# Hybrid encoder layer on eight cores: samples ahead of the prompt, nine instead of seventeen Fourier units in the first stage

**Trace summary.** One profiled execution on the slowest core, in us unless ns is written; L12 is line 12 of the kernel. 1 busy time (PEld: TensorE's weight loads), 2 busy tenths in 40 slices (PEclk: granted clock), 3 DMA queues, 4 the chain that ended last, 5 costly groups with the idle time before them and its releaser, 6 DMA issues.

```text
span 4005.1 us, 103809 instructions; the slowest of 8 cores (3987.5 to 4005.1 us)
## 1 busy us (share of the span) xinstructions
PE 3909.4 (98%) x34545; PEld 2348.7 (59%) x35056; DVE 2445.8 (61%) x4461; ACT 1929.0 (48%) x3931; POOL 330.4 (8%) x602
## 2 busy tenths in 40 slices
PE   8998999999999999999999999999999999999998
PEld 5665565555655555555555555555555555555554
DVE  5555556666666666666666666666666666666665
ACT  5555544444444444444444444444444444444443
POOL 2221200000000000000000000000000000000000
PEclk9999999999999999999999999999999999999999
DMA  9999964444443544444443343343334433433432
GB/s 254 242 256 293 279 145 104 115 104 106 115 107 94 121 105 102 114 108 103 110 98 88 103 104 96 87 103 98 91 97 104 100 86 103 100 92 94 104 84 66
DMA packets 595005, 488.10 MB, mean 122 GB/s; under 512 B 458624, under 2 KB 528064, under 8 KB 585920
## 3 DMA queue, kind: packets, MB, share of 16 engines
q1 hardware_dynamic: 539968, 366.71, 38.1%
q0 software_dynamic: 31344, 82.67, 7.6%
q10 hardware_dynamic: 23184, 32.06, 2.3%
HBM read 291.90 MB, written 106.37 MB: 99 GB/s over the span
## 4 chain that ended last, share of the span: by engine, by line
PE 91%; DMA 3%; DVE 2%; ACT 2%; issue 2%; ACTq 0%; SPq 0%; DVEq 0%; POOL 0%; POOLq 0%
PE ps L876 43%; PE ps L882 11%; PE ps L939 11%; PE ps L911 10%; PE ps L408 3%; PE ps L398 3%; PE ps L1076 3%; PE ps L921 2%; DMA x<-xs 2%; DVE tr L1216 2%; ACT tr L1102 1%; PE ps L388 1%; PE ps L979 1%; PE ps L470 1%; DMA gd_p<-gs 1%
## 5 line engine op out<-in xcount | busy, mean ns | idle before, releaser
L876 PE MATMUL ps<-Win,hT 128*128 128x384 bf16 (+1 forms) x8831 | 1855.1, 355 | 16.0 <-issue 2.9
L876 PEld LDWEIGHTS ps<-Win,hT 128*128 128x128 bf16 x9216 | 860.3, 98 | 764.2 <-issue 4.1
L1216 DVE SCALAR_TENSOR_TENSOR tr<-tr,ps 128x512 f32<-128x512 f32 x512 | 352.2, 688 | 778.4 <-PE ps L911 671.9
L882 PE MATMUL ps<-hT,Win 128*128 128x128 bf16 x8192 | 521.0, 220 | 2.7 <-ACT Pn L1148 1.3
L882 PEld LDWEIGHTS ps<-hT,Win 128*128 128x128 bf16 x8192 | 481.9, 98 | 62.1 <-issue 3.1
L939 PE MATMUL ps<-Wo,mT 128*128 128x512 bf16 x2032 | 480.1, 379 | 0.0
L1102 ACT ACTIVATE tr<-ps 128x512 f32<-128x512 f32 x512 | 307.2, 600 | 146.8 <-PE ps L876 127.7
L1102 ACT ACTIVATE ta<-ps 128x512 f32<-128x512 f32 x256 | 153.1, 598 | 443.8 <-PE ps L876 288.1
L939 PEld LDWEIGHTS ps<-Wo,mT 128*128 128x128 bf16 x2032 | 198.8, 98 | 239.7
L1148 ACT ACTIVATE Pn<-ps 128x512 bf16<-128x512 f32 x512 | 260.0, 590 | 7.7 <-PE ps L921 7.7
L1216 DVE SCALAR_TENSOR_TENSOR ta<-ta,ps 128x512 f32<-128x512 f32 x256 | 174.8, 683 | 119.0 <-ACT ta L1102 118.9
(11 more groups left out here) (143 smaller groups left out, 4753.2 us busy)
## 6 DMA issues: line engine op xcount, KB each, us to landing
x<-xp SPq DMA_DIRECT2D x32, 1024.0 KB, 11.1
x<-xs SPq DMA_DIRECT2D x32, 1024.0 KB, 16.9
xl<-xp SPq DMA_DIRECT2D x64, 512.0 KB, 3.8
yp<-xl POOLq DMA_DIRECT2D x64, 512.0 KB, 3.4
xe<-xs SPq DMA_DIRECT2D x64, 512.0 KB, 3.7
xl<-xs SPq DMA_DIRECT2D x64, 512.0 KB, 3.8
ys<-xl POOLq DMA_DIRECT2D x63, 512.0 KB, 3.3
xe<-xp SPq DMA_DIRECT2D x60, 512.0 KB, 3.9
```

The source lines that it names most:

```text
L876: mm = pe.matmul(bk[bank][:, 0:n_], lhsT=h[:, k, :], rhs=Win[k][:, col:col + n_], start=(k == 0), stop=(k == 7))
L882: mm = pe.matmul(bk[bank][:, ch * 128:(ch + 1) * 128], lhsT=Win[k][:, col + ch * 128:col + (ch + 1) * 128], rhs=h[:, k, :], start=(k == 0) ...
L1216: dve.scalar_tensor_tensor(out=dst, in0=dst, scalar=1.0, in1=bk[BY], op0=ALU.add, op1=ALU.mult).then_inc(m_m, 1)
```

**Timings so far.**

| what | value |
|---|---|
| time, median of 3 runs | 4004.49 us (4002.28 to 4009.15) |
| the profiled execution's own time | 4006.64 us |
| span of the profiled core (core 2, the slowest) | 4005.1 us |
| spans of the eight cores | 3987.5 to 4005.1 us |
| TensorE matmul busy | 3909.4 us (98%) |
| VectorE busy | 2445.8 us (61%) |
| ScalarE busy | 1929.0 us (48%) |
| moved by DMA | 488.10 MB, mean 122 GB/s |

**Computes.**

```python
def fourier_mix(u):
    # u: (B, S, F_WIDTH) -> real part of orthonormal 2-D DFT over (positions, group channels)
    yr = jnp.fft.fft2(ug, axes=(1, 3), norm="ortho").real
...
def hybrid_layer(x, mem, ...):
    h = rmsnorm(x, g_norm)
    z = h @ w_in                                   # 1024 -> 5888
    u_f, gate_f, qkv_na, gate_na, q_ca, gate_ca, g_merge = jnp.split(z, cuts, axis=-1)
    y_f = (fourier_mix(u_f) * jax.nn.silu(gate_f)) @ w_f_out
    y_na = (o_na * jax.nn.silu(gate_na)) @ w_na_out     # 2-D neighbourhood attention
    y_ca = (o_ca * jax.nn.silu(gate_ca)) @ w_ca_out     # attention into 256 memory tokens
    gm = jax.nn.sigmoid(g_merge).reshape(B, S, N_BRANCH, D)
    merged = gm[:, :, 0] * y_f + gm[:, :, 1] * y_na + gm[:, :, 2] * y_ca
    return x + merged @ w_out                      # then a final rmsnorm
```

**Patch.** The samples are put ahead of the prompt in both stages. The spectral stage does the second step of the first sample only, 9 units from tile 76 on, one every fifth tile. The other sample's 9 units run in main tiles 2 to 26, one every third tile, and the prompt's 17 in main tiles 29 to 61, one every second tile. The other edits follow from the new order: which source, store, table row, key and value memory belongs to which tile, and the counts that the waits stand on.

```diff
-SEQS = ((0, 64), (64, 32), (96, 32))
+SEQS = ((0, 32), (32, 32), (64, 64))
+MEM_OF = (1, 2, 0)
...
-UNITS = [('p', 0, j) for j in range(17)] + [('s', b, j) for b in range(2) for j in range(9)]
+UNITS = [('s', b, j) for b in range(2) for j in range(9)] + [('p', 0, j) for j in range(17)]
...
-NP_U = 17
+NP_U = 9
...
-TILE_OF = {78 + 3 * J: J for J in range(NP_U)}
-TILE_OF_J = [78 + 3 * J for J in range(NP_U)]
+TILE_OF = {76 + 5 * J: J for J in range(NP_U)}
+TILE_OF_J = [76 + 5 * J for J in range(NP_U)]
 NU = len(UNITS)
-MAIN_UNIT = {3 * (J - NP_U) + 2: J for J in range(NP_U, NU)}
-SEQ_LH = ((128, 65), (64, 33), (64, 33))
-N_YB = [sum(4 if k < 64 else 8 for k in range(n + 1) if k % 2 == n % 2) for n in range(NT_ALL)]
+MAIN_UNIT = {3 * (J - NP_U) + 2 if J < 18 else 2 * (J - 18) + 29: J for J in range(NP_U, NU)}
+SEQ_LH = ((64, 33), (64, 33), (128, 65))
+N_YB = [sum(8 if k < 64 else 4 for k in range(n + 1) if k % 2 == n % 2) for n in range(NT_ALL)]
...
-            if n in (64, 96):
-                sp.wait_ge(s_ynm, 16 * (9 if n == 64 else 18))
-                sp.wait_ge(s_ymm, 16 * (8 if n == 64 else 16))
+            if n in (32, 64):
+                sp.wait_ge(s_ynm, 16 * (9 if n == 32 else 26))
+                sp.wait_ge(s_ymm, 16 * (8 if n == 32 else 24))
```

More of the change, by code:

```diff
@@ L204, in build_nc @@
     xs_c = xs.rearrange("b (r c) d -> (b r) c d", c=64)
-    vd_c = {'p': vd[0:8192].rearrange("(r c) d -> r c d", c=64), 's': vd[8192:16384].rearrange("(r c) d -> r c d", c=64)}
-    x_main = [(xp, 0), (xs[0], 64), (xs[1], 96)]
-    y_main = [yp, ys[0], ys[1]]
+    vd_c = {'s': vd[0:8192].rearrange("(r c) d -> r c d", c=64), 'p': vd[8192:16384].rearrange("(r c) d -> r c d", c=64)}
+    x_main = [xs[0], xs[1], xp]
+    y_main = [ys[0], ys[1], yp]
     def rows_of(parts, g):
@@ L415, in pe_G @@
             pe.wait_ge(s_f1, 32)
-            pe.matmul(bk[5][:, 0:392], lhsT=F1['p' if a < 64 else 's'], rhs=US[a % 2], start=True, stop=True).then_inc(a_g, 1)
+            pe.matmul(bk[5][:, 0:392], lhsT=F1['s' if a < 64 else 'p'], rhs=US[a % 2], start=True, stop=True).then_inc(a_g, 1)
         def pe_Tp(pe, f):
@@ L539, in y_store @@
             W(en, t_ed, T_D[J + 1])
-            sq = 0 if kind == 'p' else 1 + bb
+            sq = 2 if kind == 'p' else bb
             yn, ym, syn, sym = (YN[J % 2], YM[J % 2], s_yn[J % 2], s_ym[J % 2]) if J < NP_U else (YNM, YMM, s_ynm, s_ymm)
@@ L549, in g_store @@
             c0 = 2 * (w % 32)
-            act.dma_start(out=gd['ps'[w // 32]][:, c0:c0 + 2, :], in_=GS[w % 3]).then_inc(s_gs[w % 3], 16)
+            act.dma_start(out=gd['sp'[w // 32]][:, c0:c0 + 2, :], in_=GS[w % 3]).then_inc(s_gs[w % 3], 16)
         def act_wp(act, k):
@@ L577, in v_store @@
             c0 = 2 * (w % 32)
-            act.dma_start(out=vd_c['ps'[w // 32]][:, c0:c0 + 2, :], in_=VS[w % 4].rearrange("p c h d -> p c (h d)")).then_inc(s_vs[w % 4], 16)
+            act.dma_start(out=vd_c['sp'[w // 32]][:, c0:c0 + 2, :], in_=VS[w % 4].rearrange("p c h d -> p c (h d)")).then_inc(s_vs[w % 4], 16)
         def act_d(act, u):
@@ L792, in x_load @@
             elif w < 32:
-                src = xp_c[:, 2 * w:2 * w + 2, :]
+                src = xs_c[:, 2 * w:2 * w + 2, :]
             else:
-                src = xs_c[:, 2 * (w - 32):2 * (w - 32) + 2, :]
+                src = xp_c[:, 2 * (w - 32):2 * (w - 32) + 2, :]
             sp.dma_start(out=X2[v % 4], in_=src).then_inc(s_x[v % 4], 16)
@@ L815, in g_load @@
                     W(sp, t_pb[h], N_PB[h][before])
-            row = 128 * (j if kind == 'p' else NP_U + j)
+            row = 128 * (j if kind == 'p' else 17 + j)
             sp.dma_start(out=r32, in_=rtd[row:row + 128, :]).then_inc(s_r, 16)
@@ L837, in sp_spectral @@
                     f = (v - 46) // 2
-                    sp.dma_start(out=XP[f], in_=rows_of([xp, xs[0], xs[1]], f)).then_inc(m_xp[f], 16)
+                    sp.dma_start(out=XP[f], in_=rows_of(x_main, f)).then_inc(m_xp[f], 16)
                 if v - 2 in MEM_PAIR:
@@ L974, in pe_main @@
                     pe.wait_ge(m_e, CEX[i + 1])
-                    if i in (0, 64, 96):
+                    if i in (0, 32, 64):
                         pe.wait_ge(m_vm, 16 * (_seq_of(i)[0] + 1))
@@ L1040, in pe_main @@
                     pe.wait_ge(m_c, n + 1)
-                    if n in (0, 64, 96):
+                    if n in (0, 32, 64):
                         pe.wait_ge(m_km, 16 * (_seq_of(n)[0] + 1))
@@ L1130, in act_main @@
                     for r in range(2):
-                        act.wait_ge(s_yn[r], 16 * (9 - r))
-                        act.wait_ge(s_ym[r], 16 * 8)
+                        act.wait_ge(s_yn[r], 16 * (5 - r))
+                        act.wait_ge(s_ym[r], 16 * 4)
                 act_tanh_unit(act, i, 0)
@@ L1358, in sp_xe @@
             W(sp, m_xn, f)
-            sp.dma_start(out=XE, in_=rows_of([xp, xs[0], xs[1]], f)).then_inc(m_xe, 16)
+            sp.dma_start(out=XE, in_=rows_of(x_main, f)).then_inc(m_xe, 16)
         def sp_yb(sp, n):
@@ L1367, in sp_yb @@
                 for r in range(2):
-                    sp.wait_ge(s_yn[r], 16 * (9 - r))
-                    sp.wait_ge(s_ym[r], 16 * 8)
-            if n in (64, 96):
-                sp.wait_ge(s_ynm, 16 * (9 if n == 64 else 18))
-                sp.wait_ge(s_ymm, 16 * (8 if n == 64 else 16))
+                    sp.wait_ge(s_yn[r], 16 * (5 - r))
+                    sp.wait_ge(s_ym[r], 16 * 4)
+            if n in (32, 64):
+                sp.wait_ge(s_ynm, 16 * (9 if n == 32 else 26))
+                sp.wait_ge(s_ymm, 16 * (8 if n == 32 else 24))
             L, H = SEQ_LH[s]
@@ L1382, in sp_km @@
             W(sp, m_s, 2 * SEQS[s][0])
-            sp.dma_start(out=KM.rearrange("p a b -> p (a b)"), in_=kmd[s]).then_inc(m_km, 16)
+            sp.dma_start(out=KM.rearrange("p a b -> p (a b)"), in_=kmd[MEM_OF[s]]).then_inc(m_km, 16)
         def sp_vr(sp, f):
@@ L1390, in sp_vm @@
             W(sp, m_pvc, SEQS[s][0])
-            sp.dma_start(out=VM.rearrange("p a b c -> p (a b c)"), in_=vmd[s]).then_inc(m_vm, 16)
+            sp.dma_start(out=VM.rearrange("p a b c -> p (a b c)"), in_=vmd[MEM_OF[s]]).then_inc(m_vm, 16)
         def sp_main(sp):
@@ L1408, in sp_main @@
                         sp_vr(sp, g)
-                if i + 1 in (64, 96):
-                    sp_km(sp, 1 + (i + 1 == 96))
+                if i + 1 in (32, 64):
+                    sp_km(sp, 1 + (i + 1 == 64))
                 if i == NT_ALL:
@@ L1436, in sp_main @@
                     W(sp, m_out[i % 2], 16 * (i // 2))
-                    sp.dma_start(out=XL[i % 2], in_=rows_of([xp, xs[0], xs[1]], i)).then_inc(m_xl[i % 2], 16)
+                    sp.dma_start(out=XL[i % 2], in_=rows_of(x_main, i)).then_inc(m_xl[i % 2], 16)
                 if i in MAIN_UNIT:
@@ L1445, in sp_main @@
                     sp.dma_start_transpose(out=FT, in_=FB).then_inc(m_ft, 16)
-                if i + 1 in (64, 96):
-                    sp_vm(sp, 1 + (i + 1 == 96))
+                if i + 1 in (32, 64):
+                    sp_vm(sp, 1 + (i + 1 == 64))
         with nc.Block() as block:
```

**Forecast.** The prediction took TensorE to bound the main stage and transfers, with late x loads, the end of the spectral stage. Its terms, -26 + 7 = -19 us, gave 3985 us, between 3975 and 3996.

**After the run.** Change in run time: -0.46%.

The changed kernel takes 0.9954 of the time of the kernel before, with a 95% interval of 0.9941 to 0.9967: 18.4 us less than 4004.49 us (13 to 24 us less by the interval), so about 3986 us; the four executions compared lie between 3984.43 and 3988.36 us. Measured once more in a later session, the same kernel gave 0.9948 (0.9934 to 0.9962). Some executions of all these kernels were disturbed by a lower TensorE clock on one or both dies; they are left out of every comparison.

What follows compares the result with a forecast made beforehand.

Steps and rivals of the forecast that it cites:

- 26 us off the spectral stage: Spectral stage: eight full units leaving, 8.5 of 63.1 MB, shorten it by 26 us, between TensorE and transfer limits.
- 7 us back in the main stage: Main stage: eight more full units at 0.87 us each cost 7 us, its DMA engines having room.
- What bounds the stretch: End of spectral stage, 300 to 500 us: DMA engines busy 0.98 to 1.04, x late, TensorE idle 22.4 us.
- The order of the loads: Spectral stage: SyncE's 99.8 us of waits for second-step matmuls hold up x loads; wider unit spacing should nearly end them.
- The order of the sequences: Both stages: the two samples' tiles coming first changes no amount of work.
- The other side: Spectral stage stays transfer-bound at about 250 GB/s, shrinks only 2 us; main-stage units cost 7 us: 4009 us.

**Why the prediction was right in its time, and where its steps missed.**

The time came out as forecast: a sum of -19 us (26 us off the spectral stage, 7 us back in the main stage) and 3985 us were predicted, and 0.9954 of 4004.49 us, -18.4 us, was measured. The first main unit is the first Fourier unit of the main stage, in tile 2 of both kernels, so its start marks the end of the spectral stage. The main cause is that the end of the spectral stage was limited by transfers, and that the eight second-step units which left it were 8.5 MB of them. With those transfers alone put back into the changed kernel, in the same forms and with no arithmetic, the first main unit started 36.9 us later and the kernel took 1.0053 of the time before.

- **What bounds the stretch.** The prediction read saturated DMA engines, late loads of x and an idle TensorE between 300 and 500 us. This is right. With eight units gone the loads of x land after 14.0 us instead of 18.8 us. ScalarE's wait for x falls from 46.0 to 17.2 us and TensorE's wait for ScalarE's eviction of v from 19.1 to 4.4 us (means of the cores, 280 to 500 us). With the transfers of the eight units put back without their arithmetic the latter is 26.5 us. The Trainium skill (DMA: Bandwidth & Descriptors, Issuing engines are not separate DMA queues) says that DMAs run on the same 16 engines and interleave, whichever engine started them. By that rule the unit's stores on ScalarE's queue and its loads on SyncE's both delay x. The trace agrees as far as it goes: between 280 and 500 us before the change SyncE's transfers took 71.0% of the 16 engines' time, ScalarE's 21.8% and GpSimd's 7.1%. What the stores alone cost, no run shows.
- **26 us off the spectral stage.** 26.6 us were measured in the mean of the cores. It holds about 7 us of TensorE time of eight units and some 20 us of stalls and lost clock. The clock came back with the idle time, as the prediction had it: 1.00 from 350 us on, where it had been 0.93 to 0.98 on the profiled core. That the number is so close is partly luck. It was not added up from causes, but taken between two limits: the 8.5 MB are 30 us at 287 GB/s, and TensorE's own work would have allowed 39 us less.
- **7 us back in the main stage.** It was 8.4 us (3406.3 against 3397.9 us from the first main unit to the end, in the mean of the cores). The term was read a little short: 0.87 us was taken from gate product to gate product around one unit, and eight times that is 7.0 us. A gate product further on in the same tile then starts 0.16 us late, a pause for which the profile shows no cause, and the 0.87 us ends before it. Such pauses come 25 times for 4.0 us between 560 and 2200 us, instead of 18 times for 2.9 us. With a unit in every second tile the starts of two units lie 54.92 us apart (1529.97 and 1584.89 us in the trace), 1.00 us over two tiles of 26.96 us. Eight times that is 8.0 us, and the last 0.4 us lies within the spread of the cores (3397.1 to 3400.3 us before, 3404.7 to 3407.3 us after).
- **The order of the loads.** The prediction named a second source of the late x: SyncE sat 99.8 us in waits for the second-step matmuls, with the x loads behind them, and the wider spacing would end that. The wait did vanish, but it had cost little. With it put back alone, 82.7 us of it, the kernel took 0.9943 of the time before (0.9924 to 0.9962), which is the full gain within its interval; TensorE's wait for the eviction of v rose by about 5 us, to 9.5 us. With the extra transfers in place, the hold moved the first main unit by 2.4 us. As a cause beside the bytes this step was wrong: the total wait of a queue's engine was read as a cost, while the same engine also waited for free x buffers, 50.8 us before the change and 145.9 us after it (270 to 510 us). It was mostly ahead of its work.
- **The order of the sequences.** That samples first changes no amount of work fits what was measured: with the order alone, and the split of the units as before, the kernel took 1.0016 (0.9982 to 1.0050).
- **The other side.** The forecast gave 4009 us if the stretch had gone on at the 250 GB/s of the time before 300 us. It ran at 285 to 310 GB/s from 300 to 450 us.

What stays open is why 8.5 MB of extra transfers cost 36.9 us when taking 8.5 MB out gained some 20 us of stalls. The extra transfers went with the eight full units that remained, one doubled burst every five tiles, and not with units of their own every third tile; whether that is the reason was not tried.

**What to carry to other kernels.**

Where one stage is limited by transfers and the next by TensorE, work with many bytes and few matmuls belongs in the second: here eight units cost about 1 us each there and gave back more than 3 us each in the first. Count a wait of the engine that issues loads as a cost only after asking whether that engine would have waited for a free buffer anyway. Read the price of inserted work over several periods of the loop, not around one instance.

**What the runs showed of the hardware.**

Copies from DRAM to DRAM were far dearer than loads into SBUF with the same bytes. With 5.3 MB of table and g copied within DRAM and 3.2 MB of extra stores, the first main unit started 79 us later (659.6 against 580.6 us, both on one chip and with SyncE held), and with the same 5.3 MB loaded into SBUF and the same stores, 37 us later (608.1 against 571.2 us, on another chip). On the profiled cores the DMA engines were equally full (0.99 to 1.02), but moved 221 to 245 GB/s against 284 to 301 GB/s between 300 and 450 us.
